# Casting passes 4 to 7 of the first layer's MLP weights from memory to memory during the first tiles, instead of in the first group's own loads

### Which function is being tuned?

```python
def trunk(x, ...):
    for l in range(DEPTH):                       # D_MODEL = 1024, D_FF = 4096
        h = rms_norm(x, attn_norm[l])
        mix, nk, nv, ns = mixer(h, ..., w_in[l], ...)   # window attention + HGRN2 recurrence
        x = x + jnp.einsum('ble,ed->bld', mix, w_o[l])
        h = rms_norm(x, mlp_norm[l])
        u = jnp.square(jax.nn.relu(jnp.einsum('bld,df->blf', h, w_up[l])))
        x = x + jnp.einsum('blf,fd->bld', u, w_down[l])
    return rms_norm(x, final_norm), ...
```

### Which lines change?

The constant `PRE = 4` splits the first layer's passes. Passes 0 to 3 are loaded and stored as before. Passes 4 to 7 become eight entries at the head of `CASTS`, issued by GpSimd one at each of the steps P1, P5 and KT of tiles 1 to 5 until the eight are used up, so in tiles 1, 2 and 3. Each reads 2 MB of float32 and writes 1 MB of bf16 scratch. The first group then loads passes 4 to 7 from scratch on SyncE's hardware queue, and SyncE no longer stores them. The casts rotate over four semaphores, so at most four are in flight, in place of two.

```diff
+PRECAST = [(kind, k) for k in range(1, 6) for kind in ('P1', 'P5', 'KT')]
+PRE = 4
-CASTS = ([('in', 1, i) for i in range(6)] + [('o', 1, i) for i in range(2)]
+CASTS = ([(w, 0, p) for p in range(PRE, NPASS) for w in ('up', 'dn')] + [('in', 1, i) for i in range(6)] + [('o', 1, i) for i in range(2)]
...
             add(what, None, n=i)
+        if (kind, n) in PRECAST and n_use.get('cast', 0) < 2 * (NPASS - PRE):
+            cast = use('cast')
+            add('CAST', None, n=cast, what=CASTS[cast])
...
-        wu_st, wd_st, w_cast = sigs('wu_st', 3), sigs('wd_st', 2), sigs('w_cast', 2)
+        wu_st, wd_st, w_cast = sigs('wu_st', 3), sigs('wd_st', 2), sigs('w_cast', 4)
...
-                    en.wait_ge((wu_ld if s['q'] < NPASS else wu_hw)[c % 3], c)
+                    en.wait_ge((wu_ld if s['q'] < PRE else wu_hw)[c % 3], c)
...
-                    en.wait_ge((wd_ld if s['q'] < NPASS else wd_hw)[s['q'] % 2], s['q'])
+                    en.wait_ge((wd_ld if s['q'] < PRE else wd_hw)[s['q'] % 2], s['q'])
...
                 elif kd_ == 'WU':
                     c = s['c']
-                    if s['q'] < NPASS:
+                    if s['q'] < PRE:
                         en.wait_ge(mb_full, s['prior'])
                         en.wait_ge(wu_st[c % 3], c - 3)
                         load_wu(s['l'], s['p'], c)
                 elif kd_ == 'WD':
-                    if 2 <= s['q'] < NPASS:
+                    if 2 <= s['q'] < PRE:
...
-                    if n >= 2:
-                        en.wait_ge(w_cast[n % 2], n - 2)
+                    if n >= 4:
+                        en.wait_ge(w_cast[n % 4], n - 4)
...
                 elif kd_ == 'WU':
                     q, l, p_, c = s['q'], s['l'], s['p'], s['c']
                     r = c % 3
-                    if c < 2 * NPASS + 3:
+                    if c < 2 * PRE + 3:
                         en.wait_ge(wu_ld[r], c - 3)
                         e.dma_start(out=w_ub[0][c - 3], in_=wu_ring[r][:]).then_inc(wu_st[r].h, wu_st[r].up(c - 3, 16))
-                    if q >= NPASS:
+                    if q >= PRE:
                         en.wait_ge(mb_full, s['prior'])
-                        if c < 2 * NPASS + 3:
+                        if c < 2 * PRE + 3:
                             en.wait_ge(wu_st[r], c - 3)
                         cl_ = c % (2 * NPASS)
-                        if l == 0:
+                        if l == 0 and p_ < PRE:
                             en.wait_ge(wu_st[cl_ % 3], cl_)
                         else:
                             n = CASTS.index(('up', l, p_))
-                            en.wait_ge(w_cast[n % 2], n)
+                            en.wait_ge(w_cast[n % 4], n)
                         e.dma_start(out=wu_ring[r][:], in_=w_ub[l][cl_]).then_inc(wu_hw[r].h, wu_hw[r].up(c, 16))
```

More of the change, by code:

```diff
@@ L1795, in pool_program @@
                     for dst, src in parts:
-                        e.dma_start(out=dst, in_=src.rearrange("(k p) n -> p k n", p=128)).then_inc(w_cast[n % 2].h, w_cast[n % 2].up(n, 16))
+                        e.dma_start(out=dst, in_=src.rearrange("(k p) n -> p k n", p=128)).then_inc(w_cast[n % 4].h, w_cast[n % 4].up(n, 16))
                 elif kd_ == 'P1':
@@ L2079, in sp_program @@
                     if q >= 2:
-                        if q < NPASS + 2:
+                        if q < PRE + 2:
                             en.wait_ge(wd_ld[q % 2], q - 2)
                             e.dma_start(out=w_db[0][q - 2], in_=wd_ring[q % 2][:]).then_inc(wd_st[q % 2].h, wd_st[q % 2].up(q - 2, 16))
-                        if q >= NPASS:
+                        if q >= PRE:
                             en.wait_ge(mb_full, s['prior'])
-                            if q < NPASS + 2:
+                            if q < PRE + 2:
                                 en.wait_ge(wd_st[q % 2], q - 2)
-                            if l == 0:
+                            if l == 0 and p_ < PRE:
                                 en.wait_ge(wd_st[p_ % 2], p_)
```

### Where does the old version spend its time?

The page is one execution under the profiler, slowest core; times in us unless marked ns, Lnnn a source line. Parts: engine busy times, 40 slices in busy tenths (PEclk is TensorE's granted clock), DMA queues, the critical chain, the costliest instruction groups (busy, mean ns, idle before and its releaser), DMA issues.

```text
span 2782.7 us, 53609 instructions; the slowest of 8 cores (2747.6 to 2782.7 us)
## 1 busy us (share of the span) xinstructions
PE 2501.9 (90%) x16249; PEld 1428.8 (51%) x16249; DVE 1515.7 (54%) x3176; ACT 1331.4 (48%) x3322; POOL 846.9 (30%) x1292
## 2 busy tenths in 40 slices
PE   2678897999999989999999999989898889999898
PEld 1345554565555545555555555545454445555454
DVE  0334444555655567555666554555465445567556
ACT  1555454555556533455555534454356555543312
POOL 2433232223334210334344302222243554420000
PEclk8799999999999999999999999999999889999999
DMA  9628787669677988589979762263225322245622
GB/s 143 104 95 137 154 191 190 167 166 194 149 152 134 196 191 244 158 195 183 178 156 189 191 222 72 99 185 138 91 100 170 119 84 77 57 122 167 200 98 95
DMA packets 268468, 414.15 MB, mean 149 GB/s; under 512 B 73264, under 2 KB 189152, under 8 KB 258400
## 3 DMA queue, kind: packets, MB, share of 16 engines
q1 hardware_dynamic: 170160, 334.44, 37.1%
q0 software_dynamic: 98032, 76.29, 22.9%
HBM read 396.65 MB, written 143.65 MB: 194 GB/s over the span
## 4 chain that ended last, share of the span: by engine, by line
PE 66%; DMA 10%; ACT 8%; issue 6%; DVE 5%; POOL 3%; SPq 1%; ACTq 0%; DVEq 0%; POOLq 0%
PE MB L1192 17%; PE MB L1200 17%; PE FB L972 13%; PE BB L1105 5%; DMA w_in_sb<-w_in 2%; PE FB L993 1%; PE FB L1017 1%; PE FB L1019 1%; DMA w_ub<-wu 1%; DMA wu<-w_up 1%; PE BB L977 1%; PE FB L1024 1%; POOL ft L1834 1%; ACT uT L1445 1%; DMA w_db<-wd 1%
## 5 line engine op out<-in xcount | busy, mean ns | idle before, releaser
L1192 PE MATMUL MB<-hTm,wu 128*128 128x384 bf16 (+4 forms) x4608 | 713.6, 300 | 53.2 <-DMA wu<-w_up 17.9
L1200 PE MATMUL MB<-wd,uT 128*128 128x512 bf16 (+1 forms) x2880 | 731.2, 383 | 21.6 <-DVE xacc L1684 10.1
L972 PE MATMUL FB<-w_in_sb,hT 128*128 128x512 bf16 (+1 forms) x2504 | 569.5, 372 | 53.5 <-DMA w_in_sb<-w_in 42.4
L1684 DVE SCALAR_TENSOR_TENSOR xacc<-MB,r2t,xacc 128x512 f32<-128x512 f32 (+1 forms) x720 | 531.5, 745 | 145.3 <-PE MB L1200 133.9
L1677 DVE TENSOR_TENSOR uT<-uT 128x384 bf16<-128x384 bf16 (+4 forms) x576 | 262.8, 458 | 611.0 <-ACT uT L1445 608.8
L1192 PEld LDWEIGHTS MB<-hTm,wu 128*128 128x128 bf16 x4608 | 423.7, 99 | 284.6 <-issue 79.8
L1445 ACT ACTIVATE uT<-MB 128x384 bf16<-128x384 f32 (+4 forms) x576 | 244.7, 427 | 518.8 <-PE MB L1192 516.8
L1200 PEld LDWEIGHTS MB<-wd,uT 128*128 128x128 bf16 (+1 forms) x2880 | 268.9, 100 | 289.6 <-issue 49.3
L972 PEld LDWEIGHTS FB<-w_in_sb,hT 128*128 128x128 bf16 x2504 | 244.2, 100 | 306.9 <-issue 83.3
L1225 ACT ACTIVATE ft<-FB,sstat 128x512 f32<-128x512 f32 x135 | 92.7, 687 | 244.0 <-PE FB L972 237.1
L1105 PE MATMUL BB<-w_o_sb,tq 128*128 128x512 bf16 x720 | 176.7, 391 | 3.2 <-ACT tq L1370 2.9
(11 more groups left out here) (210 smaller groups left out, 3467.8 us busy)
## 6 DMA issues: line engine op xcount, KB each, us to landing
wu<-w_ub SPq DMA_DIRECT2D x128, 512.0 KB, 5.1
wd<-w_db SPq DMA_DIRECT2D x64, 1024.0 KB, 6.8
X<-x SPq DMA_DIRECT2D x53, 512.0 KB, 5.4
xp<-X SPq DMA_DIRECT2D x45, 512.0 KB, 4.9
xacc<-xp SPq DMA_DIRECT2D x43, 512.0 KB, 5.9
x<-xacc SPq DMA_DIRECT2D x32, 512.0 KB, 5.5
w_ub<-w_up POOLq DMA_DIRECT2D x32, 512.0 KB, 16.7
w_db<-w_dn POOLq DMA_DIRECT2D x16, 1024.0 KB, 27.1
```

The lines of the kernel that those rows point to most:

```text
L972: ins = e.matmul(FB[fb % 2][:, 0:c1 - c0], lhsT=hT[:, kc, :], rhs=w_in_sb[:, kc, c0:c1], start=(kc == 0), stop=(kc == 7))
L1192: ins = e.matmul(MB[m % 3][:, 0:ntok], lhsT=wu[:, kc, f0:f0 + 128], rhs=hTm[:, kc, s['c0']:s['c0'] + ntok], start=(kc == 0), stop=(kc == 7))
L1200: ins = e.matmul(MB[m % 3][0:np_, :], lhsT=uT[s['ui']][:, fc, s['off']:s['off'] + np_], rhs=wd[:, fc, half * 512:(half + 1) * 512], start= ...
L1684: e.scalar_tensor_tensor(out=xh, in0=MB[m % 3][0:np_, :], scalar=r2t[0:np_, t['g']:t['g'] + 1], in1=xh, op0=ALU.mult, op1=ALU.add).then_in ...
```

### How fast was the old version?

| what | before |
|---|---|
| time, median of 3 | 2776.61 us (2773.87 to 2812.44) |
| the profiled execution | 2783.8 us; span 2782.7 us, on its slowest core (core 3) |
| busy share of the span | PE 90%, DVE 54%, ACT 48%, POOL 30% |
| chain that ended last | PE 66%, DMA 10%, ACT 8%, issue 6%, DVE 5%, POOL 3% |
| DMA queues, share of 16 engines' span | hardware 37.1%, software 22.9% |
| first matmul with `wu`, first with `w_ub` data loaded | 162.9 us; loads issued from 399.1 us |

### What happened to the run time?

The kernel needs nearly the same time, 0.31% less.

The changed kernel takes 2769.85 us (median of 22 runs), the kernel before 2781.45 us (22 runs beside them). The ratio is 0.9969, 95% interval 0.9958 to 0.998: a gain of 0.31%, or about 8.6 us (0.0031 x 2781.45), with 5.6 to 11.7 us as the interval. The profile after is of core 2 (span 2764.5 us), that of before of core 3 (2782.7 us); the lines of the new kernel are numbered five higher, so L1192 has become L1197.

What follows compares the result with a forecast made beforehand. The prediction took the kernel as TensorE-bound (90% busy), but bound by latency and transfers where the change acts. It summed -20 - 2 - 3 + 9 = -16 us to 2761 us, expecting 2742 to 2781 us in 8 of 10 cases.

Steps and rivals of the forecast that it cites:

- The cost of the casts, charged with 9 us: Between mixer and MLP: small transfers get slower and GpSimd, on the first tiles' path, issues twelve more transfers; 9 us added.
- 73 us of full DMA time idle between 70 and 210 us: DMA engines 0.65 and 0.31 busy there; the casts, 120 to 180 us in all, nearly fit and land before pass 4.
- GpSimd's part of that cost: On the path of the first tiles: GpSimd issues twelve more transfers, charged within the 9 us.
- the case against the forecast: Casts crowd first tiles' transfers, land late, block GpSimd in the mixer: 45 us lost, about 2802 us; over 2% slower: 0.04.
- The gain, forecast as 20 + 2 + 3 = 25 us: 20 us of TensorE's weight-load waits, 2 us of its rotary-result wait and 3 us from a higher granted clock removed.
- only 20 of the 30.1 us of these waits: From 210 to 490 us: some 12 us of casting-load waits and 8 us of the second group's load waits go.
- two of the three waits for casting loads, 12 us: First group: about two of TensorE's three casting-load waits, some 12 of 17.9 us, belong to passes 4 to 7.
- The 3 us for the granted clock: In the stretch with the longest waits, the granted clock, 0.90, may rise a little with fewer gaps: 3 us gained.
- The 2 us expected from GpSimd: GpSimd no longer waits for free buffers, so part of TensorE's 4.4 us rotary-result wait may go, say 2 us.
- No change in the later groups, and an early gain carried to the end: After the early region: later groups are unchanged, and TensorE carries an early gain to the end.

### Why was the prediction right in direction and wrong in size?

**The main cause of the measured outcome.** The change wins and loses almost the same. It takes away all of TensorE's waits for weight loads in the first group and at the start of the second. With the casts left out, and passes 4 to 7 loaded from the copies of passes 0 to 3, so with wrong weights, the kernel is 50 us faster (ratio 0.9821), or 36 us by position, that is, by when TensorE starts the same weight load, here 487 us into the kernel before. Against that, the casts make the second tile's way from mixer to MLP, a store to memory and a load back, one behind the other, 22.7 us longer (30.8 in place of 8.1 us). With 3.3 us that were lost ahead of it, the first MLP pass starts at 188.9 in place of 162.9 us. With the casts added and nothing else changed, the kernel is 21.8 us slower (ratio 1.0078), 31 us by position. The rest of the kernel is bound by TensorE and carries both to the end: 8.6 us are left.

**The cost of the casts, charged with 9 us: this is the step that failed.** The prediction named this way, that small transfers between mixer and MLP get slower, but no row stood behind its 9 us. It had found 73 us of full DMA time idle between 70 and 210 us, into which the casts nearly fit. They did fit: the DMA engines' busy share rose from 0.65 to 1.07 and from 0.31 to 0.64 in the two halves of that window, about 53 us of full DMA time, and no load of passes 4 to 7 kept TensorE waiting. But idle time summed over a window says nothing about the moment when a transfer on the critical path is due. From 150 to 190 us, on core 2 in both kernels, the DMA lines are, first before, then after (busy tenths in 40 slices of 1 us; packets and MB of the queues and the time that they took, as a share of 16 engines):

```profile
DMA  0057000198379600000000000000000000000000
...
q1 hardware_dynamic: 1616, 2.10, 16.1%
```

```profile
DMA  0015999989999997999999997999999999998652
...
q0 software_dynamic: 4692, 3.15, 75.0%
q1 hardware_dynamic: 1616, 2.10, 18.7%
```

The same 1616 packets of the hardware queue, the hand-over among them, had the engines nearly to themselves before; after, the casts kept them busy for 75% of the stretch. The packets themselves took 16% longer in sum (18.7 in place of 16.1%), while the hand-over took 30.8 in place of 8.1 us; so most of the added time reads as waiting between packets, not as slower packets. With only the last four casts added to the kernel before, three of them issued from 149 to 167 us, the loss is 25.8 us by position; in a kernel that casts only passes 6 and 7, by the four casts that are issued between 95 and 132 us, the same amount of data, it is 5.4 us. These early casts met the first tile's hand-over (its store took 14.3 in place of 2.1 us), but TensorE does not need that tile before the second. The Trainium skill says, on the page "DMA: Bandwidth & Descriptors", section "Issuing engines are not separate DMA queues", that transfers of all issuing engines run on the same 16 DMA engines and interleave; the trace agrees: SyncE's store of 256 KB on the hardware queue went from 2.10 to 14.57 us beside GpSimd's casts on the software queue.

**GpSimd's part of that cost** was thought to lie in issuing twelve more transfers and, in the case against the forecast, in being blocked by them. With an eighth of the data and the same twelve transfers the time did not change measurably (ratio 1.0013, 0.9973 to 1.0053) and the first MLP pass began at 163.6 us, so the issuing is not the cost. And in the changed kernel GpSimd has no wait for a cast from 85 to 235 us.

**The gain, forecast as 20 + 2 + 3 = 25 us, was too small by 11 us or more.** The mechanism was right: TensorE waited for the casting loads of the first group and for loads behind the last stores. But only 20 of the 30.1 us of these waits were expected to go, and all 30.1 us did; the run without casts shows no wait for a weight load and 36 us of gain by position. One reason is a misreading: the prediction put two of the three waits for casting loads, 12 us, down to passes 4 to 7. In the trace of before all three, 17.9 us, end with a load of passes 4, 5 and 6 (the 10th, 12th and 14th of the sixteen half-pass loads, issued at 296.3, 328.6 and 357.9 us). The 3 us for the granted clock were not measured apart; it rose from 0.90 to 1.00 in the stretch from 420 to 490 us. The 2 us expected from GpSimd, freed from its waits for buffers, hardly came: TensorE's wait for the rotary result is 3.6 us after 4.4 us.

**How the errors met.** A cost of 31 us where 9 were charged and a gain of 36 us where 25 were forecast pull in opposite directions, so that 16 us were forecast and 8.6 us measured. That the measured time of 2769.85 us lies inside the stated 2742 to 2781 us is luck in this sense: with the right cost and the forecast gain the sum would have been +6 us (31 - 25), outside that range.

**No change in the later groups, and an early gain carried to the end:** right. The lead of 7.3 us at 487 us is 6.3 us at the last weight load.

**What stays open.** The two parts add up by position (+31.1 - 36.0 against -7.3 us) but not as well in time (+21.8 - 50 against -8.6 us, from comparisons of their own and with wide intervals). The kernel before took 2794.22 us beside these runs and 2783.8 us in the profile that the positions are measured against, and all five variants of the kernel that were run beside it lose 7 to 10 us between 1318 and 1817 us of the kernel, whatever their edit; why is not known. Between 169 and 206 us of the kernel before, behind the long wait, the changed kernel loses another 6.1 us by position, and only 0.7 us are lost there with the casts alone; that is open too. Where the 5 us go that the early casts cost is not shown; on core 3 of the changed kernel the chain that ended last holds a load of a tile's input, issued at 124.5 us, that took 27.72 us. Whether the eight casts could be placed so that no hand-over that something waits for meets them was not tried.

### What carries over to other kernels?

Before moving bulk transfers into idle DMA time, look in the chain of waits for small transfers in that stretch that something waits for, above all for pairs that run one behind the other. Here the bulk was paid where it met such a pair (25.8 us for four casts), and cost little where it met the same pair of a tile that was not needed yet (5.4 us for four). Casting only two passes in place of four, ahead of the hand-over that TensorE waits for (ratio 0.9891), kept more than half of what is won back (22.3 of 39 us) for a sixth of the loss (5.4 of 31.8 us). And when one change has a gain and a cost in the same region, run each alone and compare the positions of one engine's program: by position a net of -7.3 us hid +31 and -36.

### What had not been expected of the hardware

A 256 KB store by the hardware queue, 2.10 us with little else on the DMA engines, took 14.57 us beside casts on the software queue, and the 256 KB load behind it 16.25 in place of 5.99 us. So a short transfer took up to seven times as long where the engines' busy share from 150 to 190 us rose from 0.16 to 0.94 (core 2, the two queues together).

A wait also costs behind its end: after TensorE's 24.3 us without work, in which it did no matmul, the granted clock was 0.50 from 188.9 to 191.0 us, that is 1.2 in place of 2.4 GHz, and 1.00 again from 196 to 200 us. The first eight matmuls of the pass took 1.86 us in place of 1.03 us.
